# One 8 KB fetch per expert slot, from a table that joins u and v

### What is the reference?

```python
def peer_ffn(h, wq, subkeys, u_tab, v_tab):
    ...
        f_s, f_i = lax.top_k(cand, PEER_TOPK)
        e = jnp.take_along_axis(cidx, f_i, axis=-1)
        g = jax.nn.softmax(f_s, axis=-1).astype(xt.dtype)
        act = jax.nn.gelu(jnp.einsum('thkd,td->thk', u_tab[e], xt))
        return jnp.einsum('thk,thkd->td', g * act, v_tab[e])
    ...

def trunk_layer(...):
    ...
    mix = jnp.concatenate([att, rw, cvo], axis=-1) @ w_out
    x = layer_norm(ALPHA * x + g1 * mix, ln1_g, ln1_b)
    h = x * (1.0 + sc2) + sh2
    x = layer_norm(ALPHA * x + g2 * peer_ffn(h, peer_wq, peer_subkeys, peer_u, peer_v), ln2_g, ln2_b)
```

### Which lines change?

u and v of an expert come to stand side by side in one DRAM table, `uv_rows`, 8 KB a row. ScalarE's queue issues 64 copies a layer of 1 MB each, DRAM to DRAM, that put v there, at places in attention, rwkv and output; u is turned into it as before, but loaded and stored in pieces of 1 MB instead of 512 KB (2 buffers in and 2 out instead of 4 and 3 of half the size). The expert stage issues one indirect fetch of 8 KB per slot instead of two of 4 KB, into 9 buffers of 8 KB instead of 8 and 10 of 4 KB; a buffer comes free when TensorE is done with the slot. Stages have eight PSUM banks instead of six, and the numbers of turns at the places are shifted. `Lsum` in rwkv takes a part of `mixT` instead of a buffer of its own.

```diff
-U_BUFS, V_BUFS, V_LAG = 8, 10, 3
-TURN_PROJECT, TURN_OPENING, TURN_SCORES, TURN_VALUES = 3, 2, 2, 1
-TURN_GRAMS, TURN_LEVEL, TURN_CHUNKS, TURN_OUT = 1, 4, 8, 4
+BUFS = 9
+TURN_PROJECT, TURN_OPENING, TURN_SCORES, TURN_VALUES = 3, 4, 2, 1
+JOIN_PART, JOIN_GRAMS, JOIN_LEVEL, JOIN_CHUNKS, JOIN_OUT = 2, 1, 3, 4, 8
+TURN_GRAMS, TURN_LEVEL, TURN_CHUNKS, TURN_OUT = 1, 3, 10, 6
...
-    c.u_rows = nc.dram_tensor("u_rows", [DEPTH * NK // 2, P, 2, D], F32, kind="Internal").ap()
+    c.uv_rows = nc.dram_tensor("uv_rows", [DEPTH * NK // 2, P, 2, 2, D], F32, kind="Internal").ap()
...
-ROWS_IN, ROWS_OUT = 4, 3
+ROWS_IN, ROWS_OUT = 2, 2
...
+def rows_join(c, act, count):
+    r = c.rows
+    end = min(r.joined + count, r.end // 2)
+    for n in range(r.joined, end):
+        v = c.dram["v"][2 * n // NK, n % (NK // 2)].rearrange("i (w f) -> i w f", w=2)
+        act.dma_start(c.uv_rows[n, :, :, 1, :], v).then_inc(c.joined, 16)
+    r.joined = end
...
 def rows_turn(c, dve, count):
...
+        n, half = divmod(m, 2)
+        if half == 0:
+            dve.wait_ge(c.rows_came[n % ROWS_IN], 16 * (n // ROWS_IN + 1))
+            if n >= ROWS_OUT:
+                dve.wait_ge(c.rows_kept[n % ROWS_OUT], 16 * QUADS * (n // ROWS_OUT))
+        out = r.turned[:, n % ROWS_OUT, :].rearrange("p (e w k f) -> p w k e f", e=QUADS, w=2, k=KD)[:, half]
+        came = r.came_in[:, n % ROWS_IN, half * D:(half + 1) * D].rearrange("p (k i e) -> p k e i", e=QUADS, k=KD)
         c.nc.vector.transpose(out, came).then_inc(c.rows_turned, 1)
...
+    for n in range(r.by_sp // 2, end // 2):
+        sp.wait_ge(c.rows_turned, 2 * n + 2)
+        turned = r.turned[:, n % ROWS_OUT, :].rearrange("p (e f) -> p e f", f=D // QUADS)
+        kept = c.uv_rows[n, :, :, 0, :].rearrange("i w (q f) -> q (i w) f", q=QUADS)
         for q in range(QUADS):
+            sp.dma_start(kept[q], turned[q * SQUARE:(q + 1) * SQUARE]).then_inc(c.rows_kept[n % ROWS_OUT], 16)
+        if 2 * (n + ROWS_IN) < r.end:
+            rows_load(c, sp, n + ROWS_IN)
...
-    def __init__(self, c, ctx, name, turns, semaphores, banks=6):
+    def __init__(self, c, ctx, name, turns, semaphores, banks=8):
...
                 for what, t in order:
+                    rows_join(c, act, JOIN_PART)
...
                     tokens(0, g, t)
+                    rows_join(c, act, JOIN_GRAMS)
...
                     for lev in range(1, N_LEVELS):
+                        rows_join(c, act, JOIN_LEVEL)
...
+                    rows_join(c, act, JOIN_CHUNKS)
                     for g, t in GT:
...
                 split_rows_high(c, s, act, mixT, hs, [1, 2])
+                rows_join(c, act, JOIN_OUT)
...
-                for n in range(TILES * ST + V_LAG):
-                    if n < TILES * ST:
-                        if n % ST == 0:
-                            pool.wait_ge(S["routed"], 2 * (n // ST) + 1)
-                        if n >= U_BUFS:
-                            pool.wait_ge(S["dots"], n - U_BUFS + 1)
-                        fetch(u_rows, u_of(n), n, u_landing(n)[0])
-                    late_n = n - V_LAG
-                    if late_n >= 0:
-                        if late_n >= V_BUFS:
-                            pool.wait_ge(S["slot_done"], late_n - V_BUFS + 1)
-                        fetch(v_rows, v_of(late_n), late_n, v_landing(late_n)[0])
+                for n in range(TILES * ST):
+                    t, k = divmod(n, ST)
+                    if k == 0:
+                        pool.wait_ge(S["routed"], 2 * t + 1)
+                    if n >= BUFS:
+                        pool.wait_ge(S["slot_done"], n - BUFS + 1)
+                    nc.gpsimd.indirect_dma_start(buffer_of(n)[:, :], None, uv_rows,
+                                                 bass.IndirectOffsetOnAxis(eid[:, t, k:k + 1], 0)).then_inc(c.landed[landing(n)], 16)
```

More of the change, by code:

```diff
@@ L125, in make_core @@
     c.rows_turned = sem("rows_turned")
-    c.u_landed = [sem(f"u_landed{i}") for i in range(U_BUFS)]
-    c.v_landed = [sem(f"v_landed{i}") for i in range(V_BUFS)]
+    c.landed = [sem(f"landed{i}") for i in range(BUFS)]
+    c.joined = sem("joined")
     c.x_dram = nc.dram_tensor("x_between_blocks", [TILES, P, D], F32, kind="Internal").ap()
     c.gate_dram = nc.dram_tensor("gate_rows", [DEPTH + 1, 2, 2, D], F32, kind="Internal").ap()
-    c.u_rows = nc.dram_tensor("u_rows", [DEPTH * NK // 2, P, 2, D], F32, kind="Internal").ap()
+    c.uv_rows = nc.dram_tensor("uv_rows", [DEPTH * NK // 2, P, 2, 2, D], F32, kind="Internal").ap()
     c.silu, c.ones = sb("cond_silu", [P, KD, 2]), sb("ones", [1, 2])
@@ L256, in rows_buffers @@
     r = Rows()
-    r.whole = ctx.enter_context(c.nc.sbuf_tensor(f"rows{l}", [P, ROWS_IN + ROWS_OUT, D], F32))
+    r.whole = ctx.enter_context(c.nc.sbuf_tensor(f"rows{l}", [P, ROWS_IN + ROWS_OUT, PIECE], F32))
     r.came_in, r.turned = r.whole[:, 0:ROWS_IN, :], r.whole[:, ROWS_IN:ROWS_IN + ROWS_OUT, :]
@@ L260, in rows_buffers, with rows_load @@
     r.by_dve = r.by_sp = r.first
+    r.joined = r.first // 2
     c.rows = r
[L264 to L268, removed]
+def rows_load(c, eng, n):
+    eng.dma_start(c.rows.came_in[:, n % ROWS_IN, :], c.dram["u"][2 * n // NK, n % (NK // 2)]).then_inc(c.rows_came[n % ROWS_IN], 16)
+def rows_join(c, act, count):
[5 more added lines that the diff above has]
+    r.joined = end
 def rows_begin(c, eng):
-    for m in range(c.rows.first, c.rows.first + ROWS_IN):
-        rows_load(c, eng, m)
+    for n in range(c.rows.first // 2, c.rows.first // 2 + ROWS_IN):
+        rows_load(c, eng, n)
 def rows_turn(c, dve, count):
@@ L294, in rows_move @@
     r = c.rows
[L295 to L298, removed]
+    end = min(r.by_sp + count, r.end)
+    for n in range(r.by_sp // 2, end // 2):
+        sp.wait_ge(c.rows_turned, 2 * n + 2)
+        turned = r.turned[:, n % ROWS_OUT, :].rearrange("p (e f) -> p e f", f=D // QUADS)
+        kept = c.uv_rows[n, :, :, 0, :].rearrange("i w (q f) -> q (i w) f", q=QUADS)
         for q in range(QUADS):
[L300 to L303, removed]
+            sp.dma_start(kept[q], turned[q * SQUARE:(q + 1) * SQUARE]).then_inc(c.rows_kept[n % ROWS_OUT], 16)
+        if 2 * (n + ROWS_IN) < r.end:
+            rows_load(c, sp, n + ROWS_IN)
+    r.by_sp = end
 def rows_end(c, sp):
     for i in range(ROWS_OUT):
-        sp.wait_ge(c.rows_kept[i], 16 * QUADS * len(range(i, c.rows.end, ROWS_OUT)))
+        sp.wait_ge(c.rows_kept[i], 16 * QUADS * len(range(i, c.rows.end // 2, ROWS_OUT)))
+    sp.wait_ge(c.joined, 16 * (c.rows.end // 2))
 def begin(c):
@@ L860, in rwkv @@
         gate, kk, kdsum, y = (s.sb(n, [P, 2, TOK]) for n in ("gate", "kk", "kdsum", "y"))
-        Lsum, kd = s.sb("Lsum", [P, 2, TOK]), s.sb("kd", [P, 2, TOK])
+        Lsum, kd = mixT[:, 4:6, :], s.sb("kd", [P, 2, TOK])
         rate1 = s.sb("rate1", [P, 2, TOK])
@@ L1628, in experts @@
         S = s.named
-        u_in, v_in = s.sb("u_in", [P, U_BUFS, D]), s.sb("v_in", [P, V_BUFS, D])
+        uv = [s.sb(f"uv{i}", [P, 2 * D]) for i in range(BUFS)]
         diag = s.sb("diag", [P, DIAGS, P])
@@ L1655, in experts, with buffer_of, landing, landings @@
         BEFORE = l * TILES * ST
[L1656 to L1669, removed]
+        uv_rows = c.uv_rows[0:(l + 1) * NK // 2].rearrange("a p two w n -> (a p two) (w n)")
+        def buffer_of(n):
+            return uv[(BEFORE + n) % BUFS]
+        def landing(n):
+            return (BEFORE + n) % BUFS
+        def landings(n):
+            return 16 * ((BEFORE + n) // BUFS + 1)
         def tile_of(j):
@@ L1679, in _ @@
             def _(pool):
-                def fetch(rows, into, n, landed):
+                for n in range(TILES * ST):
                     t, k = divmod(n, ST)
-                    nc.gpsimd.indirect_dma_start(into, None, rows, bass.IndirectOffsetOnAxis(eid[:, t, k:k + 1], 0)).then_inc(landed, 16)
-                for n in range(TILES * ST + V_LAG):
-                    if n < TILES * ST:
-                        if n % ST == 0:
-                            pool.wait_ge(S["routed"], 2 * (n // ST) + 1)
-                        if n >= U_BUFS:
-                            pool.wait_ge(S["dots"], n - U_BUFS + 1)
-                        fetch(u_rows, u_of(n), n, u_landing(n)[0])
-                    late_n = n - V_LAG
-                    if late_n >= 0:
-                        if late_n >= V_BUFS:
-                            pool.wait_ge(S["slot_done"], late_n - V_BUFS + 1)
-                        fetch(v_rows, v_of(late_n), late_n, v_landing(late_n)[0])
+                    if k == 0:
[4 more added lines that the diff above has]
+                                                 bass.IndirectOffsetOnAxis(eid[:, t, k:k + 1], 0)).then_inc(c.landed[landing(n)], 16)
             @block.sync
@@ L1725, in advance @@
                     for n in range(j * G, j * G + G):
-                        dve.wait_ge(*u_landing(n))
-                        V.tensor_tensor_reduce(u_of(n), u_of(n), h_tok[:, t, :], 1.0, 0.0, ALU.mult, ALU.add,
```

(6 more changed lines are left out.)

### What does the profiler show before the change?

One profiled execution on the slowest core, in us unless ns is written; L12 is line 12 of the kernel. 1 busy time (PEld: TensorE's weight loads), 2 busy tenths in 40 slices (PEclk: granted clock), 3 DMA queues, 4 the chain that ended last, 5 costly groups with the idle time before them and its releaser, 6 DMA issues. The chain is left out here.

```text
span 3687.0 us, 32815 instructions
## 1 busy us (share of the span) xinstructions
PE 2644.4 (72%) x10294; PEld 1502.0 (41%) x10294; DVE 2189.8 (59%) x4600; ACT 674.5 (18%) x1888; POOL 1591.9 (43%) x1578
## 2 busy tenths in 40 slices
PE   4755876756778888888758557758467777777775
PEld 2743766652222333333228447757322222222221
DVE  1567676798644444444455776667985444444445
ACT  1313111211111111111122221113111111111111
POOL 0010000007777777777720100000277777777774
PEclk7866887879999999999979568878799999999998
DMA  9886967729999999999979857974399999999996
GB/s 351 316 280 182 306 214 262 226 92 359 376 407 406 411 411 410 410 410 409 409 292 339 272 175 246 293 250 143 147 352 394 409 409 409 409 407 407 409 407 270
DMA packets 434046, 1206.40 MB, mean 327 GB/s; under 512 B 51658, under 2 KB 185290, under 8 KB 421842
## 3 DMA queue, kind: packets, MB, share of 16 engines
q0 software_dynamic: 221184, 805.40, 55.4%
q1 hardware_dynamic: 210516, 390.41, 31.4%
q10 hardware_dynamic: 2176, 8.49, 0.6%
HBM read 1061.47 MB, written 142.64 MB: 327 GB/s over the span
## 5 line engine op out<-in xcount | busy, mean ns | idle before, releaser
L1858 PE MATMUL acc<-exp_v_in,exp_diag 128*128 128x512 f32 x3072 | 1520.9, 626 | 541.9 <-ACT exp_diag L1827 499.8
L1727 DVE CUSTOM_DVE_ANT_0 exp_u_in<-exp_u_in,h_tok 128x1024 f32<-128x1024 f32 x768 | 940.4, 1225 | 977.3 <-DMA exp_u_in<-u_rows,exp_eid 975.7
L1682 POOL DMA_INDIRECT exp_u_in<-u_rows,exp_eid x768 | 758.5, 988 | 1293.6 <-DVE exp_eid L1802 1032.8
L1858 PEld LDWEIGHTS acc<-exp_v_in,exp_diag 128*128 128x128 f32 x3072 | 542.8, 194 | 1508.5 <-DMA exp_v_in<-in_v,exp_eid 950.4
L1682 POOL DMA_INDIRECT exp_v_in<-in_v,exp_eid x768 | 795.0, 1035 | 234.2 <-issue 167.1
L287 DVE STREAM_TRANSPOSE rows<-rows 128x1024 f32<-128x1024 f32 x256 | 312.4, 1234 | 261.9 <-DMA u_rows<-rows 242.3
L1836 ACT ACTIVATE exp_gel<-exp_dot 128x2 f32<-128x2 f32 x384 | 78.1, 203 | 1706.3 <-DVE exp_dot L1727 1706.3
L1827 ACT ACTIVATE exp_diag<-ident,exp_w 128x128 f32<-128x128 f32 x768 | 260.0, 386 | 0.3
L547 PE MATMUL project_bank<-project_hs,project_ws 128*128 128x384 f32 x960 | 177.6, 347 | 34.7 <-DVE project_hs L535 22.3
L547 PEld LDWEIGHTS project_bank<-project_hs,project_ws 128*128 128x128 f32 x960 | 174.7, 197 | 37.6 <-DVE project_hs L535 22.9
L653 POOL TENSOR_TENSOR att_conv_z<-pT 128x768 f32<-128x768 f32 x2 | 3.6, 1809 | 397.9 <-POOLq L104 397.9
(11 more groups left out here) (294 smaller groups left out, 2529.3 us busy)
## 6 DMA issues: line engine op xcount, KB each, us to landing
u_rows<-rows SPq DMA_DIRECT2D x1024, 128.0 KB, 4.5
rows<-in_u SPq DMA_DIRECT2D x252, 512.0 KB, 6.0
ring<-in_w_ada SPq DMA_DIRECT2D x48, 1024.0 KB, 8.0
ring<-in_w_in SPq DMA_DIRECT2D x20, 1024.0 KB, 9.2
ring<-in_wq SPq DMA_DIRECT2D x16, 1024.0 KB, 6.3
exp_u_in<-u_rows,exp_eid POOLq DMA_INDIRECT x768, 7.9
exp_v_in<-in_v,exp_eid POOLq DMA_INDIRECT x768, 7.9
ring<-in_w_out SPq DMA_DIRECT2D x8, 1024.0 KB, 8.0
```

What stands on the lines that cost most here:

```text
L1682: nc.gpsimd.indirect_dma_start(into, None, rows, bass.IndirectOffsetOnAxis(eid[:, t, k:k + 1], 0)).then_inc(landed, 16)
L1727: V.tensor_tensor_reduce(u_of(n), u_of(n), h_tok[:, t, :], 1.0, 0.0, ALU.mult, ALU.add, dot[:, j % 8, n % G:n % G + 1]).then_inc(S["dots"], 1)
L1858: ins = nc.tensor.matmul(acc[2 * t + h][:, :], diag[:, n % DIAGS, :], v_of(n)[:, 512 * h:512 * h + 512], start=(k == 0), stop=(k == ST - 1))
```

### What were the times without the change?

| what | before |
|---|---|
| time, median of 3 | 3710.78 us (3703.74 to 3725.74) |
| the profiled execution | 3689.13 us, span 3687.0 us |
| TensorE busy | 2644.4 us (72%) |
| VectorE busy | 2189.8 us (59%) |
| GpSimd busy | 1591.9 us (43%) |
| ScalarE busy | 674.5 us (18%) |
| moved by DMA | 1206.40 MB, mean 327 GB/s |
| of that by the indirect fetches' queue | 805.40 MB in 221184 packets, 55.4% of 16 engines' span |
| by SyncE's and ScalarE's queues | 390.41 MB in 210516 packets, 31.4% |

### What was predicted before the run?

It took full DMA engines to bound the expert stages, and the copies not to fit into free DMA time before them: 3711 - 100 (single fetch) + 190 (copies, both layers), about 3800 us, range 3610 to 3920.

### What happened to the run time?

Change in run time: +11.7%.

The changed kernel takes 4148.23 us (median of four, 4138.91 to 4151.3) against 3710.65 us: a ratio of 1.1169, with a 95% interval of 1.113 to 1.1208. That is 438 us more.

A forecast was written before the change was run, and what follows sets the result against it.

The forecast's parts named there:

- the 95 us a layer for the copies: Between attention and output: v's copies, priced at 245 us of DMA, don't fit and lengthen each layer by 95 us, 190 in all.
- about 200 us free per layer: DMA slices 2 to 8 and 22 to 28, the stages before the experts: about 200 us of DMA time free per layer.
- the other 50 us, for shared stretches: Stages before the experts: sharing DMA with the copies stretches the turns, part of the 95 us put on each layer.
- 100 us on one 8 KB fetch per slot: Expert stages: 8 KB fetches run at 430 GB/s, so 805 MB take 1873 us in place of 1972, about 100 us less.
- Nine shared buffers: Expert stages: nine slots shared by u and v hold back fewer transfers than 8 plus 10, but enough.
- The strongest way to the other side: Copies cost 164 us a layer and fit, mixers lose 20 each, fetches reach 440 GB/s: about 3610 us; chance of faster 0.38.
- the page's rate: Copies between HBM tensors at the Trainium skill's 207 to 214 GB/s: about 320 us a layer, kernel some 3870 us.

### Why was the prediction wrong?

The changed kernel takes 438 us more than before. I forecast 90 us more, with 3920 us as the upper end; the direction was right and the size was not. The main cause is the copies of v: added alone to the kernel before, they cost 326 us. Two smaller parts of the turning, which I had not priced, cost 121 us (the transposes' new read order) and 72 us (whole pieces of 1 MB) in the changed kernel, and the expert stages gave back 78 us. 326 less 78 plus 121 plus 72 makes 441 us; 438 were measured. These are steps from one kernel to the next, so they add up nearly by themselves, and the size of a step depends on the order: with the copies taken out of the changed kernel and run first, they cost 269 us, the read order 148 us and the whole pieces 110 us.

- **The step that failed: the 95 us a layer for the copies, worked out from "about 200 us free per layer".** I took 245 us of DMA for a layer's copies, of which 45 us don't fit into 200; the other 50 us, for shared stretches, came from no row. The copies cost 163 us a layer. Their own price was fair: alone they took 426 us for both layers, 213 us each. The room was wrong in two ways. First, the slices that I averaged include scoring, where the change issues no copy; there lay 81 us of the first layer's some 200 free us, and they stayed free. In attention, rwkv and output, where the copies stand, 125 us were free. Second, that room was hardly used: with the copies added 88 us of it were still free, and the three stages grew by 165 us. The reason is that VectorE turns the u table inside the stages' chain and waits for its transfers; the engines were already full while it turned (a share of 1.01 in a stretch of rwkv), and the copies stood just there. Waits for stores in front of the transposes rose from 242 to 541 us in both layers together. Two runs bear it out: half the bytes at the same places cost 145 us, nearly half, though about 100 us of DMA a layer would have fitted into the 125 us; and with the copies spread into stages of low DMA share, scoring among them, the cost fell from 334 to about 250 us. In the first layer most of what remained showed in rwkv (73 us) and in scoring (54 us), where ScalarE was also held by its own issues; how much of the 250 us is the engines' time and how much this holding was not settled.
- **What I left out: the price of a transpose.** I carried 1.23 us over from the kernel before. The new order reads every fourth element instead of 32 neighbours, and the same instruction on the same shape takes 1.99 us. With that order alone in the kernel before, the time rose by 94 us; with it undone in the changed kernel (where the edit also makes twice as many stores of half the size), the time fell by 121 us. The diff shows the order, and the profile of before times no transpose that reads that way, so the sum needed a term with a wide bound there and had none.
- **What I left out: whole pieces.** I counted the same bytes in buffers and let it pass. Two buffers of 1 MB in place of four of 512 KB let a load start only when both halves are turned; with the old read order and no copies beside it a load takes 7.0 us to land, and the other buffer holds 2.4 us of turning. This cost 110 us without copies beside it and 72 us with them.
- **The expert stages came out nearly as forecast.** I put 100 us on one 8 KB fetch per slot, from 430 GB/s; the rate was about 418 GB/s in the second stage instead of 407, and the two stages became 78 us shorter. Nine shared buffers were enough: the DMA share stayed at 1.01. The rates account for some 52 us of the 78 (805 MB at 420 instead of 409 GB/s, an estimate); the rest wasn't traced.
- **Eight PSUM banks** changed nothing that shows: 3771.6 us against 3774.6 us with all else equal. The shifted turns add little at most, though no run has them alone: with the turning of before, and all copies run before the kernel proper and their time taken off, the kernel is 82 us faster than before, and the expert stages explain 78 of them.
- The strongest way to the other side, copies that fit into the free room, was refuted by the same runs. Even with the copies for nothing and the turning of before, the kernel would take 3621 us, so this way had some 82 us to win.
- The Trainium skill (DMA: Bandwidth & Descriptors, Latency and other measured facts) gives 207 GB/s per direction for copies between HBM tensors in runs of 16 KiB at a row pitch of 512 KiB, and 214 GB/s at a padded pitch, which it calls full. The trace doesn't agree for the copies of this case, in runs of 4 KB: alone, they moved 326 GB/s with the engines full. I gave some 3870 us for the page's rate, but 320 us in place of 245 in my sum makes about 3950 us, or 3850 without the 50 us for shared stretches. That either is nearer to 4148 than my 3800 is an accident, as the error lay in the room and not in the rate.

A version better than both was found on the way: the kernel before with one more buffer for turned pieces (four in, four out), and the loads issued ahead of the stores, takes 3671.65 us, a ratio of 0.9913 (0.9882 to 0.9944), under 1% less. Without the new order of issue it takes 3677.56 us, which is the same within the intervals.

### What carries over to other kernels?

Free time on the DMA engines, averaged over stages, is no room for more transfers: count only the stages in which the new transfers will stand, look there at the stretches in which an engine on the chain waits for its transfers, and charge most of the new traffic's DMA time there (here 0.7 to 0.8 of it showed). Price a layout pass (here 67 MB a layer) before the gain that it enables: the gain was 78 us for both layers, and the copies took 426 us of DMA by themselves. When a diff changes the order in which an instruction reads, its old duration no longer holds; and when it merges buffers into fewer and larger ones, compare the time that the remaining ones hold with the time that a load takes to land.

### What was not expected of the hardware?

- VectorE's 32 x 32 transpose of 128 x 1024 float32 takes 1234 ns when it reads 32 neighbouring elements at a time and 1990 to 2005 ns when it reads every fourth one; the spread is small (1928 to 2080 ns), and it is nearly the same in a kernel without any copies (1931 to 2078 ns).
- Copies from DRAM to DRAM in runs of 4 KB, with nothing beside them, moved 326 to 332 GB/s; the fetches into SBUF moved 407 to 409 GB/s in most of the second expert stage in runs of 4 KB and 417 to 420 GB/s in runs of 8 KB.
- Issuing transfers can hold an engine: 25 copies of 1 MB in a row kept ScalarE for 113 us, 4.5 us each, while at the places of the change, one to eight at a time, a copy took a median of 0.63 us to issue and at most 8.7 us.
- Taking one of four load buffers away (three in, five out instead of four and three) cost 74 us with the same bytes moved; adding a fourth buffer on the store side brought 33 us.
